# Five products of the gate projection's first step made in fp32 instead of from split parts

## The chip, the cores and the metric

The kernel runs on 1 core of one Trainium2 chip. The metric is the device time of one execution in microseconds (us), as the median of several runs. Times inside an execution are given in us from the start of the profiled span.

## The reference, cut to what matters

One layer of a streaming encoder: an attention and convolution part, a projection, and then a SwiGLU. 544 tokens (512 of the prompt and 32 of the sample) go through the part that is changed:

```python
xf = rms_norm(h, g_pre_ffn)                                   # 544 x 2048
ff = silu(einsum('btd,df->btf', xf, w_gate)) * einsum('btd,df->btf', xf, w_up)   # w: 2048 x 5632
h  = h + rms_norm(einsum('btf,fd->btd', ff, w_down), g_post_ffn)
```

All inputs, weights and outputs are fp32.

## The kernel before, in words

Every large product is made from *split parts*. A float32 value x is written as hi + lo, where hi is x rounded to the type fp32r and lo is the rest x - hi, again as fp32r; then x times w is hi·hi + lo·hi + hi·lo, three TensorE matmuls in fp32r for each block of 128 rows. ScalarE (ACT) makes the hi part by a cast (`tile_high` for weights, `x_high` for inputs), VectorE (DVE) the lo part by a subtraction (`tile_rest`, `x_rest`). So each product needs ACT and DVE work ahead of it.

The gate and up projections go over 44 steps (`STEPS`), even steps for gate and odd ones for up; each makes 256 columns for all 544 tokens. A step is a Strassen-Winograd product: tokens are halved (a11, a21 hold the first 1024 features, a12, a22 the last 1024; the second index is the half of features), weights are halved in both directions, and 7 products of 272 tokens x 128 columns x 1024 features take the place of 8. The seven are named after their weight tile, in the order in which TensorE (PE) makes them: B11, B21, T2, T3, T1, T4, B22, and their inputs are A11, A12, S2, S3, S1, A22, S4. T1 to T4 are differences of weight blocks, which DVE makes in place (`combine`), S1 to S4 are sums and differences of input blocks. Each product is 8 blocks of 128 features, so 24 matmuls of 272 columns in split form. The 7 sets of input parts (`xs`) are made once and stay for all 44 steps.

Between products there are copies. The step has three banks of PSUM, a, b, c. B11 is made in bank a and ACT copies it out (`copy_out` to `m1`) before T2 is added onto it in the same bank; after T2 comes the copy `u2`, after T3 the copy `m7`. DVE then makes the quarters of the result: `c11` (bank c + m1), `c22` (bank a + m7), `c21` (bank b + u2); the fourth is left in bank a. For a gate step ACT puts each quarter through Silu: the last two in `finish_gate`, at the head of the next step and ahead of that step's copy of `m1`.

Weights come in *panels* of 1 MB, two a step (`load_panel(step, half)`, on SyncE's DMA queue, SP), into three rotating buffers `panels[0..2]` (and `second_panel` for step 0). In the profile they are all named panel; in the rows of program order they are panel_81, panel_82, panel_83. `T2` tiles have a buffer of their own, t_raw. The split tiles go into a ring of 4 (`t_hi`, `t_lo`).

Four products are made early, from other buffers, by `pre_product` (line 1029): B11 and B21 of steps 0 and 1. So step 0 has five products left, T2, T3, T1, T4, B22, which is the place of the change. It lies between the projection's end and the steady state: the second half of tokens is squared (h_sq), summed by PE in fp32 against a matrix of -1 (`h2_sums`, line 1039), turned into a norm (rstd) by ACT, applied by DVE (`normalize`, 16 instructions), and then the sums S1, S2 (buffers s_raw) and S3, S4 (in place in resid, in the profile misc) follow. While PE waits for these it runs *filler* matmuls (`keep_busy`, line 1047, results unused), whose counts are written out by hand. From step 1's T2 on, PE has all seven sets of inputs and goes from product to product.

What guards the panels: panel (1,0), the first half of step 1's weights, goes into `panels[0]`, from which step 0's T3 and T1 are taken. Panel (1,1) goes over resid, where a11 and a21 lie. In the kernel before, the load of (1,0) waits for the lo part of step 0's T1, the third tile split (`sp.wait_ge(tile_lo, ring(0, T1) + 1)`), that of (1,1) for inputs already split.

PE's wait for step 1's first product in this place is short to state: its split weights (`tile_lo`), its split input (`xs_lo`) and the copy of step 1's B11:

```python
if q == T2:
    pe.wait_ge(m1_copied, step + 1)
```

Of the kernel before, what the change touches and what calls it, by code (L numbers as in the profile page):

```python
# [22 lines left out]
ALU = mybir.AluOpType  # L23
# [6 lines left out]
def build_layer(nc, x_prompt, x_sample, cache_k, cache_v, state_conv, meta, w_in, w_out, conv_w,  # L30
# [91 lines left out]
    with ExitStack() as ctx:  # L122
# [367 lines left out]
        def products_by(step, q):  # L490
            if step == 1 and q <= B21:
                return q + 3
            return 7 * step + q + (3 if step == 0 and q > B21 else 1)

        def ring(step, q):
            return 7 * step + q - (2 if step == 0 else PRE)

        def step_of(i):
            return (0, i + 2) if i < 5 else divmod(i + PRE, 7)

# [32 lines left out]

        def raw_tile(i):

            step, q = step_of(i)
# [3 lines left out]
            return block_of_weights(step, half, n)  # L540

        def tile_of(tiles, i):
# [17 lines left out]
        def _(sp):  # L560
# [136 lines left out]
        def _(pe):  # L697
# [383 lines left out]

            xs_needed = {A11: 1, A12: 3, S2: 5, S3: 6, S1: 7, A22: 4, S4: 8}
            for step in range(STEPS):
                j = step // 2
                for q in range(7):
                    if step < 2 and q <= B21:
                        continue
                    i = ring(step, q)
                    pe.wait_ge(tile_lo, i + 1)
                    if step == 0:  # L1090
                        pe.wait_ge(xs_lo, xs_needed[q])
                    if q == B11 and step >= 2:
# [11 lines left out]
                    if q == B22:  # L1104
                        pe.wait_ge(c22_made, step + 1)
                    product(step_bank(step, "acababa"[q]), i, q, q in (B11, B21, T3), True)

# [81 lines left out]
        def _(act):  # L1189
# [302 lines left out]
            def tile_high(i):  # L1492

                step, q = step_of(i)
                if i >= RING_T:
                    act.wait_ge(product_done, i + 1)
                if q in (B11, B21):
# [70 lines left out]

            for step in range(STEPS):
# [3 lines left out]
                if step:  # L1573
                    tile_high(ring(step, T3))
                if step == 0:
                    x_high(S3, x_block(0, KH, 1), s_made, 3)
                copy_out(m1, step, B11, "a", m1_copied)
                if step:
                    tile_high(ring(step, T1))
                if step == 0:  # L1580
                    x_high(S1, s1_raw[:, :, :], s_made, 4)
                load_hidden_after(step, 0)
# [6 lines left out]
                load_hidden_after(step, 2)  # L1589
                if step == 0:  # L1590
                    act.wait_ge(tile_lo, ring(0, B22) + 1)
                    act.wait_ge(xs_lo, 7)
                    x_high(S4, x_block(KH, KH, 0), s_made, 4)
                copy_out(m7, step, T3, "b", m7_copied)
                if step:
                    tile_high(ring(step + 1, B11))
                load_hidden_after(step, 3)
                if step:
                    tile_high(ring(step + 1, B21))
                if is_gate:  # L1600
# [61 lines left out]
        def _(dve):  # L1662
# [370 lines left out]
            V.tensor_tensor(s2_raw[:, :, :], s1_raw[:, :, :], a11, ALU.subtract).then_inc(s_made, 1)  # L2033
            x_rest(A22, 4, a22)
            V.tensor_tensor(a21, a11, a21, ALU.subtract).then_inc(s_made, 1)
            x_rest(S2, 5, s2_raw[:, :, :])
            V.tensor_tensor(a12, a12, s2_raw[:, :, :], ALU.subtract).then_inc(s_made, 1)


# [12 lines left out]
            def c22(step):  # L2052
                dve.wait_ge(product_done, products_by(step, T1))
                dve.wait_ge(m7_copied, step + 1)
                V.tensor_tensor(sum_of(step, m7, 1, 1), step_bank(step, "a"), m7[step % 2][:, :], ALU.add)\
                    .then_inc(c22_made, 1)
# [45 lines left out]

            for step in range(STEPS):
                after_up = step % 2 == 0 and step > 0
                if step:
# [4 lines left out]
                if step == 0:  # L2110
                    x_rest(S3, 6, a21)
                if step % 2 and step > 1:
                    hidden_sums(step // 2 - 1)
                if step:
# [3 lines left out]
                if step == 0:  # L2118
                    x_rest(S1, 7, s1_raw[:, :, :])
# [3 lines left out]
                if step:  # L2123
                    c11(step)
# [3 lines left out]
                if step == 0:  # L2128
                    x_rest(S4, 8, a12)
                    dve.wait_ge(xs_lo, 8)  # L2130
                    c11(step)
                if step:
                    tile_rest(ring(step + 1, B11))
                combine(step + 1, T1)
                c22(step)
                combine(step + 1, T2)
                if step:
                    tile_rest(ring(step + 1, B21))
                c21(step)
# [175 lines left out]
```

## Time and profile before

| what | value |
|---|---|
| median of 3 runs (lowest, highest) | 2405.06 us (2404.68, 2405.72) |
| the profiled execution's own time | 2404.97 us |
| its span | 2403.2 us |
| PE busy | 2377.4 us, 99% of the span |
| DVE, ACT busy | 66%, 44% |
| mean granted clock of PE | 0.999 of full speed |

The span is what the rows below are measured in; 1.8 us of the execution's time lie around it. In a row, "idle before" is time in which the engine stood still ahead of the instruction, with what ended it. Instructions of one engine overlap: a matmul's own duration of 0.29 us is no price, the distance from start to start is.

### The profile page before, as it was taken

To read this page: it belongs to the slowest core of one execution; us is meant where nothing else is said; L and a number is where in the kernel's file an instruction comes from. 1 tells how busy PE (TensorE), PEld (TensorE's weight loads), DVE (VectorE), ACT (ScalarE), POOL (GpSimd) and SP (SyncE) were. 2 spreads that over 40 slices of the span, in tenths; PEclk is the share of its full clock that TensorE was granted. 3 is DMA by queue.
4 is the path that set the end of the run, shared out by engine and by line. 5 is a ranking of instruction groups with operands and counts; after the bars stand their busy time and mean duration, and the time that the engine had idled before them with its cause. 6 is when DMAs were issued, how large, how long until landed. Compare 5 with 4: busy or idle time off the path is not lost.

```text
span 2403.2 us, 42816 instructions
## 1 busy us (share of the span) xinstructions
PE 2377.4 (99%) x18433; PEld 2339.4 (97%) x18433; DVE 1590.0 (66%) x1854; ACT 1050.4 (44%) x1306; POOL 82.5 (3%) x156
## 2 busy tenths in 40 slices
PE   8999999999999999999999999999999999999999
PEld 7999999999999999999999999999999999999998
DVE  5332433334345678877787777777777788888887
ACT  6345444432234546444444444444444433333346
POOL 0000000000002110000000000000000000000002
PEclk9999999999999999999999999999999999999999
DMA  7322232223325875244434454443544775654562
GB/s 234 88 78 67 86 85 78 81 80 88 88 80 144 248 206 169 88 139 151 148 131 156 136 170 139 135 156 124 168 138 154 259 251 207 236 171 143 177 208 88
DMA packets 365840, 346.84 MB, mean 144 GB/s; under 512 B 9133, under 2 KB 323909, under 8 KB 365141
## 3 DMA queue, kind: packets, MB, share of 16 engines
q1 hardware_dynamic: 334960, 289.99, 38.8%
q10 hardware_dynamic: 30692, 54.12, 6.2%
q8 instruction: 146, 2.39, 0.4%
q14 instruction: 42, 0.34, 0.0%
HBM read 283.08 MB, written 61.00 MB: 143 GB/s over the span
## 4 chain that ended last, share of the span: by engine, by line
PE 91%; DVE 3%; DMA 2%; ACT 2%; issue 1%; SPq 0%; ACTq 0%; DVEq 0%
PE ps L1077 37%; PE ps L468 23%; PE ps L1136 17%; PE ps L974 7%; PE ps L775 4%; PE ps L719 1%; DMA ff_lo_scr<-hid_lo 1%; DVE xs L1944 0%; DMA misc<-in_x_sample_dram 0%; ACT w_hi L448 0%; DMA w_raw<-in_w_out_dram 0%; DVE panel L2009 0%; DVE t_lo L1993 0%; DVE misc L1937 0%; PE ps L1039 0%
## 5 line engine op out<-in xcount | busy, mean ns | idle before, releaser
L1077 PE MATMUL ps<-xs,t_hi 128*128 128x272 f32 x4864 | 922.0, 289 | 4.7 <-ACT m L1533 2.5
L1077 PEld LDWEIGHTS ps<-xs,t_hi 128*128 128x128 f32 x4864 | 765.6, 189 | 5.5 <-issue 5.5
L1077 PE MATMUL ps<-xs,t_lo 128*128 128x272 f32 x2432 | 704.5, 290 | 0.0
L1993 DVE TENSOR_TENSOR t_lo<-panel,t_hi 128x1024 fp32r<-128x1024 f32 (+1 forms) x402 | 481.9, 1199 | 223.8 <-ACT t_hi L1501 220.6
L1501 ACT CAST t_hi<-panel 128x1024 fp32r<-128x1024 f32 (+1 forms) x402 | 409.9, 1020 | 434.2 <-PE ps L1136 230.6
L1136 PE MATMUL ps<-xd,t_hi 128*128 128x272 f32 x2464 | 466.7, 289 | 2.7 <-DVE y_left L2161 1.2
L1077 PEld LDWEIGHTS ps<-xs,t_lo 128*128 128x128 f32 x2432 | 458.2, 188 | 0.0
L1136 PEld LDWEIGHTS ps<-xd,t_hi 128*128 128x128 f32 x2464 | 386.9, 188 | 4.1 <-issue 4.1
L1136 PE MATMUL ps<-xd,t_lo 128*128 128x272 f32 x1232 | 355.6, 289 | 0.0
L468 PE MATMUL ps<-act_hi,w_hi 128*128 128x280 f32 (+1 forms) x1536 | 328.9, 295 | 2.2 <-DVE act_lo L1769 2.1
L468 PE MATMUL ps<-act_hi,w_lo 128*128 128x280 f32 (+1 forms) x1536 | 320.9, 290 | 0.0
L468 PE MATMUL ps<-act_lo,w_hi 128*128 128x280 f32 (+1 forms) x1536 | 320.8, 290 | 0.0
L454 DVE TENSOR_TENSOR w_lo<-w_raw,w_hi 128x1024 fp32r<-128x1024 f32 x132 | 161.2, 1223 | 174.2 <-ACT w_hi L448 174.1
L448 ACT CAST w_hi<-w_raw 128x1024 fp32r<-128x1024 f32 x134 | 140.0, 1046 | 258.6 <-PE ps L468 183.9
L468 PEld LDWEIGHTS ps<-act_hi,w_hi 128*128 128x128 f32 x1536 | 242.2, 188 | 6.0 <-DVE act_lo L1769 2.5
L468 PEld LDWEIGHTS ps<-act_hi,w_lo 128*128 128x128 f32 x1536 | 243.4, 189 | 0.0
L468 PEld LDWEIGHTS ps<-act_lo,w_hi 128*128 128x128 f32 x1536 | 243.0, 189 | 0.0
L1136 PEld LDWEIGHTS ps<-xd,t_lo 128*128 128x128 f32 x1232 | 231.7, 188 | 0.0
L974 PE MATMUL ps<-mx_hi,w_hi 128*128 128x272 f32 x512 | 149.1, 291 | 1.7 <-DVE misc L1739 1.0
L974 PE MATMUL ps<-mx_lo,w_hi 128*128 128x272 f32 x512 | 148.1, 289 | 0.0
L974 PE MATMUL ps<-mx_hi,w_lo 128*128 128x272 f32 x512 | 147.2, 287 | 0.0
L1501 ACT CAST t_hi<-t_raw 128x1024 fp32r<-128x1024 f32 (+1 forms) x68 | 69.7, 1025 | 113.1 <-PE ps L1077 69.3
(211 smaller groups left out, 2307.2 us busy)
## 6 DMA issues: line engine op xcount, KB each, us to landing
w_raw<-in_w_in_dram SPq DMA_DIRECT2D x96, 512.0 KB, 3.8
panel<-in_w_up_dram SPq DMA_DIRECT2D x44, 1024.0 KB, 5.6
panel<-in_w_gate_dram SPq DMA_DIRECT2D x43, 1024.0 KB, 5.1
panel<-in_w_down_dram SPq DMA_DIRECT2D x32, 1024.0 KB, 6.3
ff_hi_scr<-hid_hi SPq DMA_DIRECT2D x22, 952.0 KB, 4.5
ff_lo_scr<-hid_lo SPq DMA_DIRECT2D x22, 952.0 KB, 7.4
w_raw<-in_w_out_dram SPq DMA_DIRECT2D x36, 512.0 KB, 4.7
xd<-ff_hi_scr ACTq DMA_DIRECT2D x28, 544.0 KB, 8.5
```

The source lines that it names most:

```text
L448: nc.scalar.copy(w_hi[:, k % SLOTS, :], raw_slot(phase, k)).then_inc(hi_ready, 1)
L454: engine.tensor_tensor(w_lo[:, k % SLOTS, :], raw_slot(phase, k), w_hi[:, k % SLOTS, :].bitcast(F32), ALU.subtract).then_inc(lo_ready, 1)
L468: mm = nc.tensor.matmul(out[:, h, :], w[:, k, col:col + width], x[:, x_at + k, token + h * half:token + (h + 1) * half], start=begins, sto ...
L719: return nc.tensor.transpose(out, src, ident[0:n, 0:n])
L775: return nc.tensor.matmul(out, w, x, start=start, stop=True, skip_group_check=True)
L974: mm = nc.tensor.matmul(ps[:, n % 4, 0:TH], w[:, k, :], x, start=c == 0 and w is hi and part == 0, stop=c == KC - 1 and w is lo, skip_grou ...
L1077: mm = nc.tensor.matmul(out, w[:, k, :], xs[x][:, part, k, :], start=begins and k == 0 and w is hi and part == 0, stop=k == KH - 1 and w i ...
L1136: mm = nc.tensor.matmul(out[:, n, :], w[:, k, n * P:(n + 1) * P], xd[:, slot, part, k, :], start=q in (B11, B21, T3) and k == 0 and w is h ...
L1501: nc.scalar.copy(tile_of(t_hi, i), raw_tile(i)).then_inc(tile_hi, 1)
L1993: V.tensor_tensor(tile_of(t_lo, i), raw_tile(i), tile_of(t_hi, i).bitcast(F32), ALU.subtract)\
```

## The change

The five products of step 0 are no longer made from split parts. `raw_product` makes each of them with 8 plain fp32 matmuls from the unsplit weight block (in its panel, or t_raw) and the unsplit input (s_raw or resid). So the 5 weight tiles of step 0 are never split, and the ring of tiles begins at step 1. The 5 sets of split inputs that these products used are still needed from step 1 on, and are made while PE is at the fp32 products. The filler is cut from 169 to 120 matmuls. The load of panel (1,0) now waits until product T1 of step 0 is done, and that of (1,1) also for T3, since PE now reads the panel and a21 themselves. `combine` for step 1 and the splits of its tiles follow on DVE and ACT, and `c11`, `c21` and the four Silu of step 0 come after them, since their targets lie where resid is still read; `c22(0)` goes to the buffer m7 for the same reason.

```diff
         def ring(step, q):
-            return 7 * step + q - (2 if step == 0 else PRE)
+            return 7 * step + q - PRE - RAW5
...
                 if step == 1:
-                    sp.wait_ge(tile_lo, ring(0, T1) + 1)
+                    sp.wait_ge(product_done, products_by(0, T1))
...
                 if step == 1:
-                    sp.wait_ge(xs_lo, 6)
+                    sp.wait_ge(xs_lo, 5)
                     sp.wait_ge(s_made, 4)
+                    sp.wait_ge(product_done, products_by(0, T3))
...
-            for ready, n in (((s_made, 1), 18), ((s_made, 2), 16), ((xs_lo, 4), 16), ((s_made, 3), 15)):
-                pe.wait_ge(*ready)
-                keep_busy(n, 3)
+            pe.wait_ge(s_made, 1)
+            keep_busy(16, 3)
...
+            def raw_product(out, q, begins):
+
+                x = {S2: s2_raw[:, :, :], S3: resid[:, 0:KH, tokens_of(1)], S1: s1_raw[:, :, :],
+                     A22: resid[:, KH:KC, tokens_of(1)], S4: resid[:, KH:KC, tokens_of(0)]}[q]
+                w = raw_of(0, q)
+                for k in range(KH):
+                    mm = nc.tensor.matmul(out, w[:, k, :], x[:, k, :], start=begins and k == 0, stop=k == KH - 1,
+                                          skip_group_check=True)
+                mm.then_inc(product_done, 1)
...
-            for q in (T2, T3, T1):
-                tile_high(ring(0, q))
             make_rstd(4)
-            act.wait_ge(product_done, PRE)
-            x_high(A22, x_block(KH, KH, 1), x_normed, 8)
-            x_high(S2, s2_raw[:, :, :], s_made, 2)
...
+            copy_out(m1, 0, B11, "a", m1_copied)
+            act.wait_ge(product_done, PRE)
+            x_high(S2, s2_raw[:, :, :], s_made, 2)
+            x_high(S3, x_block(0, KH, 1), s_made, 3)
+            copy_out(u2, 0, T2, "a", u2_copied)
+            x_high(A22, x_block(KH, KH, 1), x_normed, 8)
+            copy_out(m7, 0, T3, "b", m7_copied)
+
+            act.wait_ge(xs_lo, 4)
+            x_high(S1, s1_raw[:, :, :], s_made, 4)
+            for q in (T2, T3, T1):
+                tile_high(ring(1, q))
+            act.wait_ge(product_done, products_by(0, B22))
+            act.wait_ge(xs_lo, 7)
+            x_high(S4, x_block(KH, KH, 0), s_made, 4)
+            silu(quarter(gate, 0, 0), (c11_made, 1))
+            act.wait_ge(c22_made, 1)
+            A(quarter(gate, 1, 1), m7[0][:, :], ACT.Silu).then_inc(silu_made, 1)
...
-            for q in (T2, T3, T1):
-                tile_rest(ring(0, q))
...
+            c22(0)
+
+            dve.wait_ge(product_done, products_by(0, T2))
+            for q in (T1, T2, T3):
+                combine(1, q)
+            for q in (T2, T3):
+                tile_rest(ring(1, q))
+            combine(1, T4)
+            tile_rest(ring(1, T1))
+            x_rest(S4, 8, a12)
+
+            dve.wait_ge(xs_lo, 8)
+            dve.wait_ge(product_done, products_by(0, B22))
+            c11(0)
+            c21(0)
```

On PE, after the filler, step 0 now reads as follows (panel_81 is `panels[0]`, misc is resid; 8 matmuls a product, T4 and B22 in one row):

```order
L1094 MATMUL ps<-s_raw,t_raw 128x272 x8
L1094 MATMUL ps<-misc,panel_81 128x272 x8
L1094 MATMUL ps<-s_raw,panel_81 128x272 x8
L1094 MATMUL ps<-misc,second_panel 128x272 x16
L1083 MATMUL ps<-xs_73,t_hi 128x272 x2
```

The second and third of them read panel_81, which before was read there only by the casts and subtractions that split it.

On ACT, this stood in the kernel before around the start of step 1, after the last input part (xs_77, S4); m_0_89 is the copy m7 of step 0, the gate rows are the Silu, m_1_86 is the copy m1 of step 1:

```order
L1533 ACTIVATE m_0_89<-ps 128x272
L1517 ACT_TABLE_LOAD
L1517 ACTIVATE gate<-gate 128x272 x2
L1501 CAST t_hi<-t_raw 128x1024
L1517 ACTIVATE gate<-gate 128x272
L1522 ACTIVATE gate<-ps 128x272
L1501 CAST t_hi<-panel_81 128x1024
L1533 ACTIVATE m_1_86<-ps 128x272
```

And this stands there now (xs_75 is S1, xs_77 is S4):

```order
L1552 ACTIVATE m_0_89<-ps 128x272
L1476 CAST xs_75<-s_raw 128x2176
L1525 CAST t_hi<-t_raw 128x1024
L1525 CAST t_hi<-panel_81 128x1024 x2
L1476 CAST xs_77<-misc 128x2176
L1536 ACT_TABLE_LOAD
L1536 ACTIVATE gate<-gate 128x272
L1606 ACTIVATE gate<-m_0_89 128x272
L1536 ACTIVATE gate<-gate 128x272
L1541 ACTIVATE gate<-ps 128x272
L1552 ACTIVATE m_1_86<-ps 128x272
```

The casts of step 1's tiles moved ahead of the part of S4 and of the Silu, and the copy m_1_86 stays last.

On DVE, the same place before, from the lo part of S4 (xs_77) on; the row gate<-ps,m_0_85 is c11, gate<-ps,m_0_89 is c22, gate<-ps,u_0_87 is c21, L2009 is `combine`:

```order
L1944 TENSOR_TENSOR xs_77<-misc,xs_77 128x2176
L2049 TENSOR_TENSOR gate<-ps,m_0_85 128x272
L2009 TENSOR_TENSOR panel_81<-panel_81 128x8x128
L2055 TENSOR_TENSOR gate<-ps,m_0_89 128x272
L2009 TENSOR_TENSOR t_raw<-panel_82,panel_81 128x1024
L2061 TENSOR_TENSOR gate<-ps,u_0_87 128x272
L2009 TENSOR_TENSOR panel_81<-panel_82,panel_81 128x8x128
L1993 TENSOR_TENSOR t_lo<-t_raw,t_hi 128x1024
```

And now, from c22 on (L2038 is `combine`, L2022 `tile_rest`):

```order
L2085 TENSOR_TENSOR m_0_89<-ps,m_0_89 128x272
L2038 TENSOR_TENSOR panel_81<-panel_81 128x8x128
L2038 TENSOR_TENSOR t_raw<-panel_82,panel_81 128x1024
L2038 TENSOR_TENSOR panel_81<-panel_82,panel_81 128x8x128
L2022 TENSOR_TENSOR t_lo<-t_raw,t_hi 128x1024
L2022 TENSOR_TENSOR t_lo<-panel_81,t_hi 128x1024
L2038 TENSOR_TENSOR panel_82<-panel_82,t_raw 128x8x128
L2022 TENSOR_TENSOR t_lo<-panel_81,t_hi 128x1024
L1973 TENSOR_TENSOR xs_77<-misc,xs_77 128x2176
L2079 TENSOR_TENSOR gate<-ps,m_0_85 128x272
L2091 TENSOR_TENSOR gate<-ps,u_0_87 128x272
```

The lo part of S4, which stood ahead of step 1's `combine`, stands behind it, and c11 and c21 behind that.

## Rows read from the trace of the kernel before

**Rows 1.** Page: the span, and busy time and instructions of each engine.

```profile
span 2403.2 us, 42816 instructions
PE 2377.4 (99%) x18433; PEld 2339.4 (97%) x18433; DVE 1590.0 (66%) x1854; ACT 1050.4 (44%) x1306; POOL 82.5 (3%) x156
```

**Rows 2.** Page, costliest group: busy, mean ns of one, idle before, its releaser.

```profile
L1077 PE MATMUL ps<-xs,t_hi 128*128 128x272 f32 x4864 | 922.0, 289 | 4.7 <-ACT m L1533 2.5
```

**Rows 3.** Timeline of PE, step 0: start, us to the end, instruction, idle before.

```profile
980.17 0.41 PE L1077 MATMUL ps<-xs,t_hi 128*128 128x272 f32 x2
...
983.08 0.29 PE L1077 MATMUL ps<-xs,t_lo 128*128 128x272 f32 x1
...
984.74 0.49 PE L1077 MATMUL ps<-xs,t_hi 128*128 128x272 f32 x2 [1.38 <-DVE xs L1944]
...
991.68 0.50 PE L1077 MATMUL ps<-xs,t_hi 128*128 128x272 f32 x2 [0.65 <-ACT m L1533]
...
995.81 0.49 PE L1077 MATMUL ps<-xs,t_hi 128*128 128x272 f32 x2 [0.85 <-DVE gate L2055]
...
1000.88 0.49 PE L1077 MATMUL ps<-xs,t_hi 128*128 128x272 f32 x2 [1.81 <-ACT m L1533]
```

**Rows 4.** Timeline of PE: the filler, and the fp32 matmuls of h2_sums.

```profile
955.10 3.83 PE L1039 MATMUL ps<-h_sq,neg 128*128 128x272 f32 x16
...
958.57 21.77 PE L1047 MATMUL ps<-xs,neg 128*128 128x272 f32 x169
```

**Rows 5.** The line of h2_sums: duration ns min/median/max, first and last start, forms.

```profile
L1039 PE MATMUL ps<-h_sq,neg x32: 392/392/497, 947.7 to 958.5; 128*128 128x272 f32 x32
```

**Rows 6.** Timeline of DVE, from S2 to step 1's tiles.

```profile
970.49 2.43 DVE L2033 TENSOR_TENSOR s_raw<-s_raw,misc 128x2176 f32<-128x2176 f32 x1
...
986.85 2.35 DVE L1993 TENSOR_TENSOR t_lo<-second_panel,t_hi 128x1024 fp32r<-128x1024 f32 x2
991.28 2.42 DVE L1944 TENSOR_TENSOR xs<-misc,xs 128x2176 fp32r<-128x2176 f32 x1 [2.08 <-ACT xs L1452]
993.74 0.44 DVE L2049 TENSOR_TENSOR gate<-ps,m 128x272 f32<-128x272 f32 x1
...
995.58 1.22 DVE L2009 TENSOR_TENSOR t_raw<-panel,panel 128x1024 f32<-128x1024 f32 x1
```

**Rows 7.** Timeline of ACT: an input's cast, Silu, a tile's cast, the copy m1.

```profile
989.24 2.01 ACT L1452 CAST xs<-misc 128x2176 fp32r<-128x2176 f32 x1 [2.75 <-DVE t_lo L1993]
...
996.89 1.05 ACT L1501 CAST t_hi<-t_raw 128x1024 fp32r<-128x1024 f32 x1 [0.76 <-DVE t_raw L2009]
...
1000.34 0.40 ACT L1533 ACTIVATE m<-ps 128x272 f32<-128x272 f32 x1
...
1033.90 0.74 ACT L1517 ACTIVATE gate<-gate 128x272 f32<-128x272 f32 x2
```

**Rows 8.** DMA issues at 941:950 (a pair; KB each, us to landing).

```profile
panel<-in_w_gate_dram SPq DMA_DIRECT2D x1, 1024.0 KB, 5.3
second_panel<-in_w_gate_dram SPq DMA_DIRECT2D x1, 1024.0 KB, 7.8
```

**Rows 9.** DMA issues at 984:1000 (a pair 0.4 us apart: (1,1), then (2,0)).

```profile
panel<-in_w_up_dram SPq DMA_DIRECT2D x1, 1024.0 KB, 5.2
panel<-in_w_gate_dram SPq DMA_DIRECT2D x1, 1024.0 KB, 9.0
```

**Rows 10.** SP's queue: issue of panels (1,0), then (1,1) 24 us later.

```profile
960.72 24.27 SPq L653 DMA_DIRECT2D panel<-in_w_up_dram  x2
```

**Rows 11.** Stretches of 1 us: length, busy of each engine, granted clock (then DMA share, GB/s).

```profile
1000.00:1001.00 1.00, 0.12 (x1) 0.14 (x2) 0.53 (x1) 1.00 (x3) 0.00 (x0) 1.00 0.00 0
...
1002.00:1003.00 1.00, 1.00 (x7) 1.00 (x6) 1.00 (x2) 0.07 (x1) 0.00 (x0) 0.50 0.00 0
...
1005.00:1006.00 1.00, 1.00 (x9) 1.00 (x8) 0.58 (x2) 0.30 (x2) 0.00 (x0) 0.89 0.77 186
```

**Rows 12.** Timeline of PE: the last matmul of step 1's T2 and the next product's first.

```profile
1005.38 0.28 PE L1077 MATMUL ps<-xs,t_lo 128*128 128x272 f32 x1
1005.50 0.42 PE L1077 MATMUL ps<-xs,t_hi 128*128 128x272 f32 x2
```

**Rows 13.** Timeline of PE at the kernel's start: four transposes, early and later.

```profile
9.35 1.12 PE L719 MATMUL ps<-ident,wide 128*128 128x128 f32 x4
...
18.82 0.60 PE L719 MATMUL ps<-ident,wide 128*128 128x128 f32 x4
```

More of the change, by code:

```diff
@@ L532, in t2_of, with raw_of @@
             return in_tile(t2_raw[:, :, :].rearrange("p k n -> p (k n)"), step)
-        def raw_tile(i):
-            step, q = step_of(i)
+        def raw_of(step, q):
             if q == T2:
@@ L540, in raw_tile @@
             return block_of_weights(step, half, n)
+        def raw_tile(i):
+            return raw_of(*step_of(i))
         def tile_of(tiles, i):
@@ L1088, in _ @@
                     i = ring(step, q)
-                    pe.wait_ge(tile_lo, i + 1)
                     if step == 0:
+                        pe.wait_ge(t_made, {T2: 2, T3: 3, T1: 1, T4: 4, B22: 4}[q])
+                        pe.wait_ge(*{S2: (s_made, 2), S3: (s_made, 3), S1: (s_made, 1), A22: (x_normed, 8),
+                                     S4: (s_made, 4)}[q])
+                    else:
+                        pe.wait_ge(tile_lo, i + 1)
+                    if step == 1:
                         pe.wait_ge(xs_lo, xs_needed[q])
@@ L1105, in _ @@
                         pe.wait_ge(c22_made, step + 1)
-                    product(step_bank(step, "acababa"[q]), i, q, q in (B11, B21, T3), True)
+                    if step == 0:
+                        raw_product(step_bank(step, "acababa"[q]), q, q == T3)
+                    else:
+                        product(step_bank(step, "acababa"[q]), i, q, q in (B11, B21, T3), True)
             for d in range(DSTEPS):
@@ L1567, in load_hidden_after @@
                         load_hidden(i)
-            for step in range(STEPS):
+            copy_out(m1, 0, B11, "a", m1_copied)
[15 more added lines that the diff above has]
+            A(quarter(gate, 1, 1), m7[0][:, :], ACT.Silu).then_inc(silu_made, 1)
+            for step in range(1, STEPS):
                 is_gate, j = step % 2 == 0, step // 2
@@ L1572, in _ @@
                     finish_gate(step - 1, j)
-                if step:
+                if step > 1:
                     tile_high(ring(step, T3))
-                if step == 0:
-                    x_high(S3, x_block(0, KH, 1), s_made, 3)
                 copy_out(m1, step, B11, "a", m1_copied)
-                if step:
+                if step > 1:
                     tile_high(ring(step, T1))
-                if step == 0:
-                    x_high(S1, s1_raw[:, :, :], s_made, 4)
                 load_hidden_after(step, 0)
@@ L1589, in _ @@
                 load_hidden_after(step, 2)
[L1590 to L1593, printed above, removed]
                 copy_out(m7, step, T3, "b", m7_copied)
-                if step:
-                    tile_high(ring(step + 1, B11))
+                tile_high(ring(step + 1, B11))
                 load_hidden_after(step, 3)
-                if step:
-                    tile_high(ring(step + 1, B21))
+                tile_high(ring(step + 1, B21))
                 if is_gate:
@@ L2033, in _ @@
             V.tensor_tensor(s2_raw[:, :, :], s1_raw[:, :, :], a11, ALU.subtract).then_inc(s_made, 1)
-            x_rest(A22, 4, a22)
             V.tensor_tensor(a21, a11, a21, ALU.subtract).then_inc(s_made, 1)
-            x_rest(S2, 5, s2_raw[:, :, :])
+            dve.wait_ge(s_made, 2)
             V.tensor_tensor(a12, a12, s2_raw[:, :, :], ALU.subtract).then_inc(s_made, 1)
+            x_rest(S2, 4, s2_raw[:, :, :])
+            x_rest(S3, 5, a21)
+            x_rest(A22, 6, a22)
+            x_rest(S1, 7, s1_raw[:, :, :])
             def sum_of(step, up, t, n):
@@ L2054, in c22 @@
                 dve.wait_ge(m7_copied, step + 1)
-                V.tensor_tensor(sum_of(step, m7, 1, 1), step_bank(step, "a"), m7[step % 2][:, :], ALU.add)\
+                V.tensor_tensor(sum_of(step, m7, 1, 1) if step else m7[0][:, :], step_bank(step, "a"), m7[step % 2][:, :], ALU.add)\
                     .then_inc(c22_made, 1)
@@ L2101, in hidden_rest @@
                     .then_inc(hid_split, 1)
-            for step in range(STEPS):
-                after_up = step % 2 == 0 and step > 0
-                if step:
+            c22(0)
[11 more added lines that the diff above has]
+            c21(0)
+            for step in range(1, STEPS):
+                after_up = step % 2 == 0
+                if step > 1:
                     tile_rest(ring(step, T3))
@@ L2109, in _ @@
                     times_gate(step - 1)
-                if step == 0:
-                    x_rest(S3, 6, a21)
                 if step % 2 and step > 1:
                     hidden_sums(step // 2 - 1)
-                if step:
+                if step > 1:
                     tile_rest(ring(step, T1))
@@ L2122, in _ @@
                 tile_rest(ring(step, T4))
-                if step:
-                    c11(step)
+                c11(step)
                 if step % 2 and step > 1:
@@ L2127, in _ @@
                 tile_rest(ring(step, B22))
[L2128 to L2133, printed above, removed]
+                tile_rest(ring(step + 1, B11))
                 combine(step + 1, T1)
@@ L2136, in _ @@
                 combine(step + 1, T2)
-                if step:
-                    tile_rest(ring(step + 1, B21))
+                tile_rest(ring(step + 1, B21))
                 c21(step)
```

9 lines of the change are left out of this document (4 added, 5 removed).

## The prediction

> **What bounds the kernel now.** I read the page first: PE is busy for 2377.4 of 2403.2 us [rows 1], so time is won or lost where PE stands still, does filler, or does dearer work. In the 44 steps PE idles for 4.7 us in all [rows 2]. The timeline of PE then shows where: 1.38, 0.65, 0.85 and 1.81 us, all of them at four starts between 984.7 and 1000.9 [rows 3], their sum 4.69. After step 1's T2 at 1000.88 no idle time is left up to the down projection, so a microsecond by which step 1's T2 starts earlier or later is one in the kernel's time. That start is the number to work out, together with the state of the clock in it.
>
> The stretch before it holds filler: 169 matmuls in 21.77 us [rows 4], the last with its own 0.29, so 0.128 apart, from 958.57 to 980.1. Then T2, T3, T1, T4, B22 of step 0 in split form: 24 matmuls start within 983.08 - 980.17 = 2.91 us [rows 3], 0.1265 apart, 3.04 us a product.
>
> The clock matters too. Its rows say 1.00 at 1000, 0.50 in the stretch from 1002 and 0.89 from 1005 [rows 11], 2.4 and 1.2 GHz; it fell after PE had stood still for 1.81 us [rows 3]. T2 of step 1 therefore took 1005.50 - 1000.88 = 4.62 us [rows 3, 12] instead of 3.04: 1.6 us lost.
>
> **The change, part by part.**
>
> *fp32 products.* The fp32 matmuls on record with this shape are those of h2_sums: 16 in the code, 32 records [rows 5], so two records a matmul. 16 records take 3.83 us, the last with its own 0.39 [rows 4, 5]: (3.83 - 0.39)/15 = 0.229 apart. A product of 8 matmuls is 16 records, 3.67 us, 0.63 more than now. Five cost 3.2 us more. These rows have the same width and both operands in fp32, so I take them as they are.
> The Trainium skill ("FP8 and Floating Point Precision", TensorE Precision Notes) says that true fp32 goes through the array in four passes; if a pass cost as much as one of our fp32r matmuls, a product would be 32 x 0.1265 = 4.05 us, 0.38 dearer than by the rows. The row, which has the operation itself, is what the sum uses.
>
> *Filler.* 120 in place of 169, with only S1 awaited in between: 958.57 + 120 x 0.128 = 973.9 us. S2 is ready at 970.49 + 2.43 = 972.9 [rows 6], before that. It does not move: the three splits of tiles removed ahead of `normalize` stood in DVE's wait for rstd, which PE's sums and ACT set, and these are untouched.
>
> *PE through step 0.* T2 runs 973.9 to 977.6, T3 to 981.3, T1 to 984.9, T4 to 988.6, B22 to 992.3. I find no wait in it. S3 is ready 2.4 us after S2, at 975.3; the casts of S2 and S3 (2.0 us each [rows 7]) end at 977.3, so the copy u2 is made at 978.2, long before T1's start; m7 at 981.8. On DVE the four lo parts of 2.4 us each [rows 6] run from 977.5 to 986.9, c22 is ready at 987.3, before 988.6. So PE is through step 0 some 6.5 us earlier than now (T2 of step 1 apart, B22 now ends at 998.9, one product after 995.81).
>
> *What is late next.* Before, panel (1,0) was issued at 960.72 [rows 10] and lay ready. Now it waits until PE has read T1 out of the same buffer. The last record of T1 ends at 985.1 (984.9 - 0.23 + 0.39), so (1,0) is issued at 985.1, (1,1) 0.4 us behind, (2,0) behind that. The first of a pair lands in 5.2 to 5.3 us and the second in 7.8 or 9.0 [rows 8, 9]. The first landing is hardly later than that of a single one, so they go one after the other and the third does not hold the second. I take 7.8: landings at 990.3 and 993.3 us. The 9.0 is kept for the range, +1.2. DVE makes T1 of step 1 in between.
>
> *From the landing to step 1.* DVE needs 1.13 from start to start for a tile (2.35 for two less 1.22 for one [rows 6]), ACT's cast of a tile 1.05, started 0.09 after its source is ready (995.58 + 1.22 = 996.80, cast at 996.89 [rows 6, 7]). T2's difference 993.3 to 994.5, T3's to 995.7; the hi of T2 is ready at 995.7, that of T3 at 996.8, of T1 at 997.8. On DVE then: lo of T2 at 995.7, lo of T3 at 996.85, T4's difference at 998.0, lo of T1 at 999.1, lo of S4 at 1000.25 (its cast, 2.0 us, ends at 999.7), which takes 2.4 and ends at 1002.65. c11 follows and takes 0.44 [rows 6]: 1003.1. Then ACT: Silu of c11, of c22, of c21 and of bank a, each 0.31 to 0.34 from the next (0.74 for two less 0.43 [rows 7]), so the copy m1 starts at 1004.4 and ends at 1004.8 (0.40 [rows 7]). PE starts 0.14 behind it, as now (1000.34 + 0.40, then 1000.88 [rows 3, 7]): at 1005.0. The split tile of T2 had been ready at 996.9; the last 8 us are the queues of DVE and ACT ahead of the copy, which is behind the Silu, which are behind c11, which is behind S4's lo part.
>
> So step 1's T2 starts at 1005.0 in place of 1000.9: **4.1 us later**. I add 0.1 for the handing over between a landed transfer and DVE, of which no row here gives the size, 0 to 0.3: 4.2. The cross-check: 18.4 us of fp32 products and 12.7 of idle time, 31.1, take the place of 15.2 of split products, 6.2 of filler, 4.7 of idle, and 0.9 between them, 27.0.
>
> *The clock.* PE now stands still for 12.7 us in one piece instead of 1.8, so T2 starts at the lower level. Before, 3.4 us at that level cost 1.6. What it costs after a longer rest no row of the steps shows. From below it may be half of that (0.8, if the level returns sooner after the start), from above 3.2, if it takes twice as long; the kernel's start, where four transposes took 1.12 us at 9.35 and 0.60 only at 18.82 [rows 13], speaks for the upper side, but those are mostly transposes with gaps. I take the same 1.6, since this is the same kind of matmul in an unbroken row; net 0.
>
> *Behind it* nothing changes: the ring's index and its wait are shifted by the same 5, panel (2,1) is issued earlier (1000.3) than its tile is needed, and the splits of T4 and B22 have 9 us.
>
> **Sum.** +4.2 us on the profiled execution's span of 2403.2 and its time of 2404.97; that is 0.09 below the median, so I predict from the median: 2405.06 + 4.2 = **2409.3 us**. What a measurement of this kernel can tell from no change is about 0.2%, 4.8 us, so the forecast is just inside: the bound is 2409.87.
>
> **Rivals.**
>
> A. *The forecast* (0.70): as above. Its own range is 2408.3 to 2410.3, from 0.8 us less on the clock to the smaller latencies that a chain of twelve hand-overs adds. About a quarter of it lies above the bound.
>
> B. *Late second panel and a slow restart* (0.18): the second landing takes 9.0 instead of 7.8 (+1.2), or the lower clock stays twice as long (+1.6), or both (+2.8): 2410.5, 2410.9, 2412.1. For it: one of two pairs on record did take 9.0 [rows 9], and PE is cold after 12.7 us. Against it: that pair's extra time is no longer data, and one such case is half of what I have.
>
> C. *Dearer fp32 products* (0.05): a weight block that changes with every matmul might load slower than the constant matrix of h2_sums. At 4.05 us a product T1 ends 3 x 0.38 = 1.1 us later and all behind it: 2410.4. This is the size that the page's four passes would give. Against it: the records of h2_sums load their weights each time as well.
>
> D. *Faster* (0.05): the copy m1 and the panels do not hold step 1. This would be so if step 1's B11 were copied and the first tile split before PE is through step 0, at 992.3: PE then starts 8.6 us earlier than now, the clock does not fall (1.6 more): 2394.9. It decides as soon as the chain from the landing to the copy is under 7 us instead of 11.7. For it: PE is through step 0 earlier and ACT is idle most of the time. Against it: the order on ACT and DVE is fixed, panel (1,0) can't be issued before 985.1, and 5.2 of landing and one difference on DVE alone pass 991.5.
>
> The rest (0.02) is no difference for a reason that I don't see.
>
> **How the numbers follow.** Slower by over 0.2%: a quarter of A (0.19), B (0.18), C (0.05) make 0.42. Within 0.2%: the rest of A and 0.02, 0.53. Faster: 0.05. The range reaches from A's lower end, 2408.2, into B, 2411.6; it leaves out D, the lowest of A and the case in which both of B come together.
>
> **What would show it.** Right: line 1094 with 80 records about 0.229 apart, from 973.9 to 992; SP's issue of a panel at 985.1; DVE idle for it until about 990.3 and again until 993.3; PE idle once, for about 12.5 us, ended by ACT's copy m1 at about 1005; a granted clock of 0.50 at the restart. Wrong: idle time between the fp32 products would say that an input or a copy is late; a PE idle ended by DVE's t_lo would say that the copy m1 is not the last; records of over 0.25 apart would be C. The total is wrong if idle time shows up behind step 1, which I exclude.

## The result and the profile after

The changed kernel takes 2411.72 us (median of 9 runs, 2410.51 to 2414.2), the kernel before 2405.13 us beside it (median of 9, 2403.45 to 2407.13): ratio 1.0028, interval 1.0019 to 1.0037, so 6.6 us slower. The forecast was 2409.3 with a range up to 2411.6.

The page of the changed kernel, with the lines that answer to [rows 1] and [rows 2]:

```profile
span 2410.8 us, 42628 instructions
PE 2374.8 (99%) x18344; PEld 2334.1 (97%) x18344; DVE 1584.0 (66%) x1849; ACT 1045.4 (43%) x1301; POOL 83.5 (3%) x156
...
L1083 PE MATMUL ps<-xs,t_hi 128*128 128x272 f32 x4784 | 907.6, 289 | 12.5 <-ACT m L1552 12.5
```

PE is busy for 2.6 us less than before and the span is 7.6 us longer. The idle time inside the steps has gone from four pieces of 4.7 us together to one piece of 12.5 us, ended by ACT's copy m1. The timeline of PE shows that piece and all that leads to it (to be held against [rows 3, 4]):

```profile
959.52 15.56 PE L1054 MATMUL ps<-xs,neg 128*128 128x272 f32 x120
974.92 3.83 PE L1094 MATMUL ps<-s_raw,t_raw 128*128 128x272 f32 x16
978.58 3.83 PE L1094 MATMUL ps<-misc,panel 128*128 128x272 f32 x16
982.25 3.83 PE L1094 MATMUL ps<-s_raw,panel 128*128 128x272 f32 x16
985.92 7.50 PE L1094 MATMUL ps<-misc,second_panel 128*128 128x272 f32 x32
1005.95 0.79 PE L1083 MATMUL ps<-xs,t_hi 128*128 128x272 f32 x2 [12.54 <-ACT m L1552]
```

The five fp32 products follow one another every 3.67 us with no gap. The queue of SP and the timeline of DVE show what is late next (against [rows 10] and [rows 6]):

```profile
986.11 0.99 SPq L659 DMA_DIRECT2D panel<-in_w_up_dram  x2
```

```profile
987.80 0.43 DVE L2085 TENSOR_TENSOR m<-ps,m 128x272 f32<-128x272 f32 x1
991.42 1.23 DVE L2038 TENSOR_TENSOR panel<-panel 128x1024 f32<-128x1024 f32 x1 [3.18 <-DMA panel<-in_w_up_dram]
994.36 1.23 DVE L2038 TENSOR_TENSOR t_raw<-panel,panel 128x1024 f32<-128x1024 f32 x1 [1.72 <-DMA panel<-in_w_up_dram]
...
996.70 1.23 DVE L2022 TENSOR_TENSOR t_lo<-t_raw,t_hi 128x1024 fp32r<-128x1024 f32 x1
...
1001.25 2.42 DVE L1973 TENSOR_TENSOR xs<-misc,xs 128x2176 fp32r<-128x2176 f32 x1
1003.70 0.44 DVE L2079 TENSOR_TENSOR gate<-ps,m 128x272 f32<-128x272 f32 x1
```

Both panels of step 1 are issued at 986.1, right at the end of product T1, and DVE waits for each of them: 3.18 us for the first and 1.72 for the second. The lo part of S4 (1001.25) stands ahead of the quarter `c11` (1003.70). ACT's timeline ends the chain (against [rows 7]):

```profile
1004.17 0.43 ACT L1536 ACTIVATE gate<-gate 128x272 f32<-128x272 f32 x1 [2.22 <-DVE gate L2079]
1004.51 0.41 ACT L1606 ACTIVATE gate<-m 128x272 f32<-128x272 f32 x1
1004.83 0.41 ACT L1536 ACTIVATE gate<-gate 128x272 f32<-128x272 f32 x1
1005.14 0.38 ACT L1541 ACTIVATE gate<-ps 128x272 f32<-128x272 f32 x1
1005.42 0.39 ACT L1552 ACTIVATE m<-ps 128x272 f32<-128x272 f32 x1
```

The split tile of T2 was ready at 996.70 + 1.23 = 997.9; the copy on which PE waits begins at 1005.42, behind four Silu. The last view is the clock, in stretches of 1 us with the columns of [rows 11]:

```profile
997.00:998.00 1.00, 0.00 (x0) 0.00 (x0) 1.00 (x2) 1.00 (x2) 0.00 (x0) 1.00 0.00 0
998.00:999.00 1.00, 0.00 (x0) 0.00 (x0) 1.00 (x2) 1.00 (x2) 0.00 (x0) 0.68 0.00 0
...
1006.00:1007.00 1.00, 1.00 (x5) 1.00 (x5) 0.23 (x1) 0.74 (x1) 0.00 (x0) 0.50 0.01 2
1011.00:1012.00 1.00, 1.00 (x7) 1.00 (x6) 0.00 (x0) 0.23 (x1) 0.00 (x0) 0.50 0.00 0
1012.00:1013.00 1.00, 1.00 (x9) 1.00 (x9) 0.00 (x0) 1.00 (x2) 0.00 (x0) 0.99 0.00 0
```

The granted clock falls while PE stands still, and PE works at 0.50 for 6 us after its restart, where it was 3.4 us before.

### The profile page after: what moved, and what is told of

Read it like the earlier page. It is cut to its first block, busy times and chain, and to the rows that moved or that the text cites. A ratio compares the mean times of both kernels' runs of the same rounds, so it can differ in the third digit from the quotient of the medians.

```text
span 2410.8 us, 42628 instructions
## 1 busy us (share of the span) xinstructions
PE 2374.8 (99%) x18344; PEld 2334.1 (97%) x18344; DVE 1584.0 (66%) x1849; ACT 1045.4 (43%) x1301; POOL 83.5 (3%) x156
## 4 chain that ended last, share of the span: by engine, by line
PE 92%; DMA 2%; DVE 2%; ACT 2%; issue 1%; SPq 0%; ACTq 0%; DVEq 0%
PE ps L1083 37%; PE ps L468 23%; PE ps L1160 18%; PE ps L981 7%; PE ps L782 4%; PE ps L726 1%; DMA ff_lo_scr<-hid_lo 1%; PE ps L1054 1%; DMA w_raw<-in_w_in_dram 0%; ACT w_hi L448 0%; PE ps L1094 0%; DMA w_raw<-in_w_out_dram 0%; DMA panel<-in_w_up_dram 0%; DVE panel L2038 0%; PE ps L1046 0%
## 5 line engine op out<-in xcount | busy, mean ns | idle before, releaser
L1083 PE MATMUL ps<-xs,t_hi 128*128 128x272 f32 x4784 | 907.6, 289 | 12.5 <-ACT m L1552 12.5
L1083 PEld LDWEIGHTS ps<-xs,t_hi 128*128 128x128 f32 x4784 | 754.0, 189 | 12.9 <-issue 12.9
L1083 PE MATMUL ps<-xs,t_lo 128*128 128x272 f32 x2392 | 693.3, 290 | 0.0
L2022 DVE TENSOR_TENSOR t_lo<-panel,t_hi 128x1024 fp32r<-128x1024 f32 (+1 forms) x400 | 479.4, 1199 | 228.2 <-ACT t_hi L1525 225.3
L1083 PEld LDWEIGHTS ps<-xs,t_lo 128*128 128x128 f32 x2392 | 451.2, 189 | 0.0
```

What stands on the lines that cost most here:

```text
L1083: mm = nc.tensor.matmul(out, w[:, k, :], xs[x][:, part, k, :], start=begins and k == 0 and w is hi and part == 0, stop=k == KH - 1 and w i ...
L2022: V.tensor_tensor(tile_of(t_lo, i), raw_tile(i), tile_of(t_hi, i).bitcast(F32), ALU.subtract)\
```

## The experiments

The runs are called c1 to c12; c11 is a run here, and `c11` in code font is the quarter of the result. All edits are against the changed kernel unless the text says before. Each kernel of the first eight runs was timed beside the kernel before on the same chip, whose medians were 2404.65 us (24 runs) for the first four and 2404.57 us (29 runs) for the next four. The changed kernel was timed beside the first four only, so the next four are compared with before. Because single executions of one kernel spread by 3 to 5 us here, I read each profile by stages as well. The table at the end of this section has them.

**The changed kernel again** (c1).

> The changed kernel once more, beside the next three on the same chip. The theory (step 1's T2 starts 4.1 us later and is made for twice as long at the lower clock, 3.1 us lost instead of 1.6) expects 5.5 to 6.6 us more than before, one idle stretch of about 12.5 us before step 1's T2, and a granted clock of 0.50 behind it. If the excess of the first measurement over 4.2 us was chance between runs, it comes out at 4 to 5 us.

Measured: 2413.37 us, ratio 1.0037 (1.0024 to 1.0049), idle 12.64 us, T2 in 4.54 us. The slowdown beyond the forecast 4.2 us is not chance: it is 6.6 us in one set and 8.7 in the other, and both intervals (from 4.6 and from 5.8 us) lie above 4.2. The median is above the 5.5 to 6.6 expected, and T2 lost 1.4 us against the 3.10 that it takes at full clock (c2), where 3.1 was expected: this theory had the size of the clock's loss wrong, and the rest of the excess lies elsewhere. The clock in this profile:

```profile
1007.00:1008.00 1.00, 1.00 (x6) 1.00 (x5) 0.34 (x1) 0.00 (x0) 0.00 (x0) 0.50 0.06 16
1008.00:1009.00 1.00, 1.00 (x9) 1.00 (x9) 0.00 (x0) 0.00 (x0) 0.00 (x0) 0.92 0.00 0
```

PE restarted at 1004.94, so full clock was back after 3.2 us, and in the first profile of the same kernel after 6.1 (1005.95, and 0.99 in the stretch from 1012). That is where their T2, 4.54 and 5.58 us, differ.

**Filler in the idle time** (c2).

```diff
                     i = ring(step, q)
+                    if step == 1 and q == T2:
+                        keep_busy(90, 3)
```

> The changed kernel with 90 filler matmuls (90 x 0.1275 = 11.5 us) between step 0's B22 and step 1's T2, where PE stands still for 12.5 us. Clock theory: the granted clock stays at 1.00 and step 1's T2 takes 3.04 us instead of 6.2, so the kernel is 3.1 us faster than the changed one, about 2.5 to 3.5 us above before. Rival (the loss is the late start alone, and low clock costs nothing): no difference from the changed kernel. Either way T2 of step 1 starts 46.4 us after the first filler, as in the changed kernel.

Measured: 2408.73 us, ratio 1.0019 (1.001 to 1.0028). The timeline of PE and two stretches of it with the clock:

```profile
991.47 11.75 PE L1054 MATMUL ps<-xs,neg 128*128 128x272 f32 x90
1004.54 0.48 PE L1083 MATMUL ps<-xs,t_hi 128*128 128x272 f32 x2 [1.32 <-ACT m L1554]
```

```profile
996.00:1000.00 4.00, 4.00 (x34) 4.00 (x33) 4.00 (x5) 3.98 (x4) 0.00 (x0) 1.00 0.00 0
1004.00:1008.00 4.00, 3.46 (x27) 3.49 (x28) 1.58 (x2) 1.49 (x4) 0.00 (x0) 1.00 0.08 26
```

Step 1 starts where it did, 46.6 us after the first filler, the clock stays at 1.00, and T2 takes 3.10 us. With useless work in the gap the kernel is 4.6 us faster than the changed one beside it and 3.0 faster than its first measurement. The rival, that only the late start counts, is out. What is left over before is 4.1 us in the medians (2.4 to 6.7), above the 2.5 to 3.5 expected; in the profiles it is 2.8 us: 4.3 of later start, less 1.1 that T2 loses in the kernel before on average, less 0.3 ahead of the filler. Not all of the gain is shown to be the filler's work: against the mean of the changed kernel's three profiles this one is 4.9 us shorter, of which only 1.8 is in T2; 1.0 is ahead of the first filler and some 2 behind step 1.

**Panel (1,1) first** (c3).

```diff
                 if step == 1:
-                    sp.wait_ge(product_done, products_by(0, T1))
+                    sp.wait_ge(xs_lo, 5)
+                    sp.wait_ge(s_made, 4)
+                    sp.wait_ge(product_done, products_by(0, T3))
+                    load_panel(step, 1)
+                    sp.wait_ge(product_done, products_by(0, T1))
...
                 load_panel(step, 0)
```

> The changed kernel with panel (1,1) issued ahead of panel (1,0): it only needs product T3 done, so it goes out about 3 us earlier, and the last of the two lands about 5.2 us behind T1's end instead of 8.2. Theory (the chain runs from the second landing over DVE and ACT to the copy m1): DVE makes T2's difference 1.7 us earlier and step 1's T2 starts 44.7 us after the first filler instead of 46.4; the kernel is 1.7 us faster than the changed one. Rival (ACT's or DVE's own queue is the limit, the landing is covered): the start stays at 46.4 us.

Measured: 2410.8 us, ratio 1.0026 (1.0015 to 1.0036). SP's queue and DVE's timeline:

```profile
982.91 3.24 SPq L659 DMA_DIRECT2D panel<-in_w_up_dram  x2
```

```profile
991.27 1.23 DVE L2038 TENSOR_TENSOR panel<-panel 128x1024 f32<-128x1024 f32 x1 [3.37 <-DMA panel<-in_w_up_dram]
992.60 1.23 DVE L2038 TENSOR_TENSOR t_raw<-panel,panel 128x1024 f32<-128x1024 f32 x1
```

DVE's second wait for a panel is gone, and step 1's T2 starts 45.0 us after the first filler instead of 46.5: 1.5 us, where 1.7 was expected (the first difference now comes straight ahead of the second). So the landing of the second panel is on the chain. The median is 2.6 us below the changed kernel beside it, where 1.7 was expected.

**The copies ahead of the Silu** (c4).

```diff
             copy_out(m7, 0, T3, "b", m7_copied)
+            copy_out(m1, 1, B11, "a", m1_copied)
...
             x_high(S4, x_block(KH, KH, 0), s_made, 4)
+            copy_out(u2, 1, T2, "a", u2_copied)
             silu(quarter(gate, 0, 0), (c11_made, 1))
```

At their old places both copies are skipped for step 1.

> The changed kernel with two of ACT's copies moved: m1 of step 1 right behind the copy m7 of step 0, u2 of step 1 ahead of the Silu of step 0. Theory (it is the order on ACT, the copy behind the Silu, that holds PE; the split tile is ready 8 us before it): step 1's T2 starts when its lo part is ready, 38.4 us after the first filler instead of 46.4, PE idle 4.6 us instead of 12.5, and the kernel is 8 us faster than the changed one, some 1.5 to 2.5 us faster than before. Rival (DVE is the limit: T1's tile, S4 and the quarters come one after the other there, so PE waits for them a product later): T2 starts early, but idle time of 4 us or more turns up ahead of T1, T4 or B22 of step 1, and the kernel gains less than 5 us.

Measured: 2405.03 us, ratio 1.0002 (0.9993 to 1.0011), 8.3 us less than the changed kernel beside it. The timeline of PE has two idle pieces left:

```profile
997.12 0.82 PE L1083 MATMUL ps<-xs,t_hi 128*128 128x272 f32 x2 [4.80 <-DVE t_lo L2025]
1012.45 0.49 PE L1083 MATMUL ps<-xs,t_hi 128*128 128x272 f32 x2 [0.46 <-DVE m L2088]
```

T2 now waits for its own split tile, 38.7 us after the first filler (38.4 expected), 7.8 us earlier than with the copy in its old place; the rival's idle time in step 1 is 0.46 us. The gain of 1.5 to 2.5 us over before did not come: T2 took 5.60 us here, at the lower clock after 4.8 us of rest, and from its end to the down projection passed 0.8 us more than before, 0.46 of it the idle time just named.

**Filler in the kernel before** (c5). Its edit is that of c2, in the kernel before, with 12 matmuls.

> The kernel before with 12 filler matmuls (1.5 us) ahead of step 1's T2, in the idle 1.81 us. Clock theory: the granted clock no longer falls at step 1's T2, which takes 3.04 us instead of 4.62, so it is up to 1.6 us faster than before; over many runs about 1 to 1.6, less where some runs of before keep the clock anyway. Rival (the low clock costs before nothing on average): no difference.

Measured: 2404.66 us, ratio 1.0001 (0.9992 to 1.001). In the profile T2 took 3.10 us at full clock, as meant, but over 11 runs nothing is won, of the 1 to 1.6 us expected, that the interval of 2.2 us to either side could show.

**More filler ahead of the products** (c6).

```diff
             pe.wait_ge(s_made, 1)
-            keep_busy(16, 3)
+            keep_busy(32, 3)
```

> The changed kernel with 136 filler matmuls ahead of the fp32 products instead of 120: these start 16 x 0.1275 = 2.04 us later. Theory (the end of product T1 releases panel (1,0), from there the chain runs to step 1): step 1's T2 starts 48.5 us after the first filler instead of 46.5, and the kernel is 2.0 us slower than the changed one. Rival (the fp32 products have slack, as the 12.5 us of idle time behind them suggest): step 1's start stays at 46.5 us.

Measured: 2411.58 us, ratio 1.0029 (1.0018 to 1.004). The timeline of PE:

```profile
957.62 17.59 PE L1054 MATMUL ps<-xs,neg 128*128 128x272 f32 x136
...
1006.12 0.79 PE L1083 MATMUL ps<-xs,t_hi 128*128 128x272 f32 x2 [12.59 <-ACT m L1552]
```

For the start of step 1 the theory holds to the tenth: step 1 starts 48.5 us after the first filler, 2.0 later, and the idle time stays 12.6. In the whole time the 2 us can't be seen: the median is no higher than the two of the changed kernel, taken in other sets. The profile had its first filler 0.8 to 1.9 us earlier than those of the changed kernel and lost nothing at the end (the table below), so as to the total this run is inconclusive.

**All four edits** (c7): those of c3 and c4, the cast of step 1's T4 also ahead of the Silu, and 24 filler matmuls between B22 and step 1's T2.

```diff
             x_high(S4, x_block(KH, KH, 0), s_made, 4)
+            tile_high(ring(1, T4))
+            copy_out(u2, 1, T2, "a", u2_copied)
...
                     i = ring(step, q)
+                    if step == 1 and q == T2:
+                        keep_busy(24, 3)
```

> The changed kernel with four edits together: panel (1,1) issued first, ACT's copies m1 and u2 of step 1 and the cast of its T4 ahead of step 0's Silu, and 24 filler matmuls (3.1 us) between B22 and step 1's T2. Theory: step 1's T2 starts 37.2 us after the first filler, at full clock, idle ahead of it 0.3 to 0.6 us; idle time ahead of T4 and B22 of step 1 together under 1 us. The kernel takes 2400.5 to 2402, some 3 to 4 us less than before. Rival (ACT's and DVE's queues in step 1 hold PE once it starts early): idle time of 2 us or more ahead of T1, T4 or B22, and no gain over the kernel with the early copies alone.

Measured: 2398.67 us, ratio 0.9978 (0.9969 to 0.9987), 5.9 us less than before. All idle time of PE within step 1, by its waits:

```profile
PE ps L1083 <- DVE t_lo L2029: 0.3, 1, 0.3
PE ps L1083 <- DVE m L2092: 0.3, 1, 0.3
```

T2 of step 1 starts 37.2 us after the first filler, as expected, and at full clock. The gain is larger than the 3 to 4 us expected; in the profiles 5.1 us of it is the earlier start and 1.1 the clock in T2, less 0.5 between T2 and the down projection. This is the version that beats both kernels.

**The kernel before with its copy moved** (c8).

```diff
                 copy_out(m7, step, T3, "b", m7_copied)
+                if step == 0:
+                    copy_out(m1, 1, B11, "a", m1_copied)
...
-                copy_out(m1, step, B11, "a", m1_copied)
+                if step != 1:
+                    copy_out(m1, step, B11, "a", m1_copied)
```

> The kernel before with one edit: ACT's copy m1 of step 1 stands right behind the copy m7 of step 0, ahead of the Silu. Theory (in the kernel before, too, the copy's place on ACT holds step 1's T2): T2 starts when its lo part is ready, at 999.5 instead of 1000.9, so 1.4 us are won, and with the idle time down to 0.5 us the clock stays up, 1.6 more: about 3 us faster than before, the same as the changed kernel with all four edits. Rival: the lo part of T3 or a later copy then holds PE and under 1 us is left.

Measured: 2403.79 us, ratio 0.9994 (0.9985 to 1.0003). T2 of step 1 starts 40.9 us after the first filler instead of 42.3, waits for its own split tile for 0.39 us, and takes 3.13 us. The 1.4 us are there in the profile; of the 3 us, only 0.8 is there in the median, inside the interval. It is 5.1 us behind the kernel with all four edits. That favours the fp32 products, but does not show it: c8 has one edit and c7 four, and whether other edits would win as much in the kernel before was not tried.

**Three more profiles of the kernel before, one of the changed one** (c9 to c12).

> The kernel before, one more profile. In the first one the granted clock fell to 0.50 at step 1's T2, which took 4.62 us. Theory (that fall is chance: the idle 1.81 us is on the edge, and most executions keep the clock, which is why 12 filler matmuls there won nothing over many runs): in most of three looks step 1's T2 takes 3.1 us. Rival (it falls each time, and the filler's gain was lost in the spread): 4.6 us each time.

> The kernel before again, the second of three looks: 3.1 us for step 1's T2 by the theory of chance, 4.6 us by the rival.

> The kernel before again, the third of three looks: 3.1 us for step 1's T2 by the theory of chance, 4.6 us by the rival.

> The changed kernel, a third profile beside these. Theory: PE restarts after 12.6 us at the lower clock every time, and only how long it stays there varies; the two profiles so far lost 1.5 and 2.8 us. Here again between 1.4 and 3.2 us, and step 1's T2 46.5 us after the first filler. Rival: it can come back at full clock, T2 in 3.1 us.

Measured: T2 of step 1 took 4.62, 4.58 and 3.10 us in the three profiles of before, single times 2404.9, 2404.17 and 2403.42 us; the changed kernel's took 4.64 after 12.7 us of idle time, time 2412.13, within what was expected. The stretches from the start of step 1's T2 in c11, with the columns as above, show a clock that does not fall after the same 1.81 us of idle time as in [rows 3]:

```profile
1000.00:1001.00 1.00, 0.26 (x2) 0.29 (x3) 0.67 (x1) 1.00 (x3) 0.00 (x0) 1.00 0.00 0
1001.00:1002.00 1.00, 1.00 (x10) 1.00 (x10) 1.00 (x2) 0.53 (x1) 0.00 (x0) 1.00 0.00 0
1002.00:1003.00 1.00, 1.00 (x10) 1.00 (x10) 1.00 (x2) 0.22 (x1) 0.00 (x0) 1.00 0.00 0
```

With the first profile that is a fall in three of four executions: neither every time nor mostly not, so neither theory of c9 is right as put.

**The profiles by stages.** Worked out from the first and last starts of PE's rows, in us: start of the first filler; from there to step 1's T2; T2 itself; from its end to the first down product; the down projection; the rest of the span.

| profile | first filler | to step 1's T2 | T2 | to down | down | rest | span |
|---|---|---|---|---|---|---|---|
| before | 958.6 | 42.3 | 4.62 | 901.9 | 470.1 | 25.7 | 2403.2 |
| before, c9 | 958.2 | 42.4 | 4.62 | 901.9 | 470.3 | 25.7 | 2403.1 |
| before, c10 | 957.6 | 42.3 | 4.58 | 902.0 | 470.2 | 25.7 | 2402.4 |
| before, c11 | 958.4 | 42.3 | 3.10 | 902.0 | 470.2 | 25.7 | 2401.7 |
| changed | 959.5 | 46.4 | 5.58 | 902.2 | 471.2 | 25.9 | 2410.8 |
| changed, c1 | 958.4 | 46.5 | 4.54 | 901.9 | 470.8 | 27.5 | 2409.7 |
| changed, c12 | 959.0 | 46.6 | 4.64 | 902.0 | 470.7 | 27.5 | 2410.4 |
| c2, filler in the gap | 957.9 | 46.6 | 3.10 | 902.0 | 470.1 | 25.7 | 2405.4 |
| c3, (1,1) first | 959.2 | 45.0 | 5.22 | 902.0 | 471.0 | 27.6 | 2410.0 |
| c4, early copies | 958.4 | 38.7 | 5.60 | 902.7 | 471.1 | 27.5 | 2404.0 |
| c5, before with filler | 959.4 | 42.4 | 3.10 | 901.9 | 470.4 | 25.7 | 2402.9 |
| c6, more filler | 957.6 | 48.5 | 5.58 | 902.2 | 470.2 | 25.7 | 2409.8 |
| c7, all four | 959.5 | 37.2 | 3.12 | 902.4 | 470.3 | 25.7 | 2398.2 |
| c8, before, early copy | 960.7 | 40.9 | 3.13 | 901.9 | 470.1 | 27.4 | 2404.1 |

## Why the prediction was right and wrong, point by point

*fp32 products: right.* 0.229 apart and 3.67 us a product, as read off h2_sums. Rival C, 4.05 us a product, is out: 16 records take 3.83 us like those of h2_sums.

*Filler and PE through step 0: right.* No wait between the five products.

*Panels: right.* Issued at T1's end, DVE waiting for both landings, 5.3 and 7.8 us behind the issue (991.42 - 986.11, and 994.36 - 986.60, with the second issue 0.49 behind the first). The third of them, (2,0), landed 10.1 us behind its issue at 987.15, so the three landed some 3 us from one another. c3 and c6 show that both the landing and T1's end are on the chain.

*The chain to the copy m1: right.* Predicted 46.4 us from the first filler to step 1's T2 (1005.0 - 958.57), measured 46.4, 46.5 and 46.6. The start is 4.2 us later, as forecast; c4 shows that it is the copy's place on ACT that holds PE.

*The clock: mis-sized.* "I take the same 1.6 ... net 0." The range for the restart, 0.8 to 3.2 us, holds the three T2 of the changed kernel, 4.54 to 5.58 us against 3.10 (1.4, 1.5 and 2.5, and with the last 0.3 more in the product behind it). They differ by how long PE worked at the lower level: full clock came back 3.2, 3.5 and 6.1 us after the restart. The single profile of before showed a loss of 1.5 us there that one of four executions does not have: 1.1 on average against 1.8, so net +0.7 in T2 and not 0.

*Behind step 1: the step that failed most.* The prediction put this at nothing ("*Behind it* nothing changes", and idle time there "which I exclude"), with a reason for the ring and the next panels only. The three profiles of the changed kernel have a mean span of 2410.3 us, the four of before 2402.6: +7.7. By stages: +0.8 ahead of the filler, +4.2 to step 1's T2, +0.7 in T2, +0.1 to the down projection, +0.7 in it, +1.3 behind it. So 2.0 us of the 3.5 beyond the forecast lie behind the gate and up steps, and 0.7 in the clock term. The first of the stages, which the prediction did not have either, is not shown to be the change's work: the first filler starts at 957.6 to 959.5 in the eight profiles of the changed kernel and its variants and at 957.6 to 960.7 in the six of the kernel before and its, with means of 958.7 and 958.8.

The 0.7 us in the down projection are idle time of PE: 3.9, 3.4 and 3.4 us in the changed kernel, 2.7 to 3.0 in the four profiles of before. Here is one instruction of DVE about 14 us into the projection, before and after, and the wait of PE behind it:

```profile
1920.42 0.30 DVE L2079 COPY hid<-gate 128x272 f32<-128x272 f32 x1 [0.73 <-DMA ff_lo_scr<-hid_lo]
```

```profile
1927.83 0.30 DVE L2109 COPY hid<-gate 128x272 f32<-128x272 f32 x1 [1.74 <-DMA ff_lo_scr<-hid_lo]
1930.92 0.48 PE L1160 MATMUL ps<-xd,t_hi 128*128 128x272 f32 x2 [1.11 <-DVE y_left L2195]
```

DVE waits for a store of hidden values to land, and the copy y_left for which PE waits stands behind it in DVE's order. The store lands 13.5 to 14.1 us after the first down product in the changed kernel (and in c3 and c4), and 12.9 to 13.2 in all other profiles, c2, c6 and c7 among them. Why it lands later is open.

The 1.3 us behind the projection are a fall of the clock near the end, in two of the three profiles. It begins within 0.6 us of the end of the last sums of one column (line 1169, 10 matmuls in 1.2 us) and reaches over the filler and the first transposes: with it the rest takes 27.4 to 27.6 us, without it 25.7 to 25.9. In c1 it looks so:

```profile
2387.00:2388.00 1.00, 1.00 (x7) 0.97 (x8) 0.00 (x0) 0.69 (x2) 0.00 (x0) 0.57 0.07 16
2388.00:2389.00 1.00, 1.00 (x6) 1.00 (x6) 0.00 (x0) 0.99 (x3) 0.00 (x0) 0.50 0.00 0
```

PE has rows without a gap in these stretches, and in the whole rest only 0.04 us of idle time, so this fall did not follow a standstill. It is there in 4 of 8 profiles of the changed kernel and its variants, and in 1 of 6 of the kernel before and its variants. Whether it comes of the change or is chance, these runs do not settle.

*Small slips.* A quarter of A's 0.70 is 0.175, where the sum of the chances has 0.19, and 2409.3 less 0.8 is 2408.5, where A's lower end is given as 2408.3 and then 2408.2. The forecast does not hang on them.

*Rivals.* B comes nearest in the number, but not in the mechanism: its late panel did not come, the slower restart (2.8 us lost) came in one of three profiles, and the larger part of the excess lay behind step 1. D, faster, failed for the reason given: the order on ACT and DVE is fixed. c4 and c7 show what was in it, though: with ACT's order changed step 1 starts 7.8 us earlier (c4), and with all four edits the kernel ends below the one before (c7).

## What to carry to other kernels

A queue in program order can hold the critical engine with an instruction that has long been ready: here a copy of 0.4 us stood behind four Silu, and its place cost 7.8 us of start (c4). When a change makes an engine read a buffer directly, look for the transfer that may now only start when that read is done, and follow it through every queue to the next start. And one profile is one execution: a fall of the clock after a gap of under 2 us may or may not be in the next, so don't set it off against one after a gap of 12 us. Nor is the rest of a kernel untouched because its code is: compare it stage by stage, in several profiles of both kernels, before putting it at nothing.

## What the runs showed of the hardware

An idle time of 1.81 us in the same place was followed by a granted clock of 0.50 in three executions of four and by full clock in the fourth. After 11.1 to 12.7 us of rest PE restarted at 0.50 in each of five profiles, and T2, 3.10 us at full clock, took 4.54 to 5.58. After 4.8 us (c4) it took 5.60, so these longer rests did not cost more. The Trainium skill ("TensorE: Matmul & The Clock Gate", What's actually happening) says that the throttled state is the default and activity releases it; the restarts at 0.50 agree. With useless matmuls in the gap (c2) T2 took 3.10 us and the kernel 3.0 to 4.6 us less, of which 1.8 is T2's by the profiles. The clock can fall without a standstill: near the end it went to 0.50 in 5 of 14 profiles, within 0.6 us of the end of some sums of one column, with at most 0.04 us of idle time from there on. A product of 8 fp32 matmuls (two records each, 0.229 us apart) took 3.67 us, and one of 24 matmuls in fp32r, the same numbers in three split parts, 3.04.
